# Splitting the query-key weights of a projection stage in two halves, with the parameter rows and the order of TensorE's work around it changed

## The diff under test

- `second_rows` is filled by SP, behind the router weights, and counted on `decay_in` (its final value goes from 144 to 176). Its four turns leave `turn_params` and become a job of their own, prm2, behind `mod_products(5)`, with a claim of a PSUM pair. The DVE copy is cut in two: columns 0 to 103 where it was, and the other 24 behind `split_lo("xc", 1)`.
- The transfer of unit qk is cut in two of 1 MB: k chunks 0 to 3 where it was, chunks 4 to 7 behind mod3.
- The splits of the column tiles 0, 1 and 2 of qk are cut in the same way, "qk0" and "qk1" (128x512 each in place of 128x1024); tile 3 stays whole and goes to the end of the group on both engines. On ACT two of the half splits stand ahead of the wait for the scales; on DVE the first stands ahead of `tokens_lo(0)`.
- On TensorE the three PSUM pairs are claimed at once, 14 fillers of the same kind as the first ones follow, and the order of the open products changes: chunk 0 with q0 and q1, mod1, chunk 1 with q0 and q1, chunks 0 and 1 with k0, mod3, then chunk 2 between the turns.

```diff
...
     jobs += ["mod1", "mod3", "modT1", "modT3", "q0", "q1", "k0", "alow", "k1", "la0"]
-    jobs += ["v0", "v1", "la1", "mod4", "v2", "mod9", "v3", "v4", "mod5", "ks0", "ks1", "modT4", "modT9", "la2"]
+    jobs += ["v0", "v1", "la1", "mod4", "v2", "mod9", "v3", "v4", "mod5", "prm2", "ks0", "ks1", "modT4", "modT9", "la2"]
     jobs += ["xc0", "xc1", "modT5", "xc2", "mod10", "xc3", "ks2", "modT10"]
...
 CHUNK_UNITS = ["qk", "v", "xc", "xv", "og", "xb"]
-SPLITS = [(name, j) for name in CHUNK_UNITS + ["wo0", "wo1"] for j in range(4)]
+QK_PARTS = {"qk0": slice(0, KC // 2), "qk1": slice(KC // 2, KC)}
+SPLITS = [(part, j) for part in QK_PARTS for j in range(3)] + [("qk", 3)]
+SPLITS += [(name, j) for name in CHUNK_UNITS[1:] + ["wo0", "wo1"] for j in range(4)]
...
         sums_back = [sem(f"sums_back{t}") for t in range(NT)]
-        p1_full = [sem(f"p1_full{i}") for i in range(7)]
+        p1_full = {i: sem(f"p1_full{i}") for i in sorted(set(PLACES))}
+        qk_low_in = sem("qk_low_in")
         w_full = [sem(f"w_full{i}") for i in range(TURNS)]
...
-        read_by = {"prm": [(param_ready, 1)], "alow": [(alow_ready, 1)], "pT": [(probsT_ready, 1)]}
+        read_by = {"prm": [(param_ready, 1)], "prm2": [(param_ready, 2)], "alow": [(alow_ready, 1)], "pT": [(probsT_ready, 1)]}
         for i, u in enumerate(MOD_ORDER):
...
                     src = w_in[0, :, IN_COLS[name]:IN_COLS[name] + 512]
-                sp.dma_start(p1w[place][:, :, :], src.rearrange("(k p) n -> p k n", p=P)).then_inc(p1_full[place], 16)
+                rows = QK_PARTS["qk0"] if name == "qk" else slice(0, KC)
+                sp.dma_start(p1w[place][:, rows, :], src.rearrange("(k p) n -> p k n", p=P)[:, rows, :]
+                             ).then_inc(qk_low_in if name == "qk" else p1_full[place], 16)
...
                 load_unit(n)
+            place, rows = unit_place("qk")[0], QK_PARTS["qk1"]
+            sp.dma_start(p1w[place][:, rows, :],
+                         w_in[0, :, IN_COLS["qk"]:IN_COLS["qk"] + 512].rearrange("(k p) n -> p k n", p=P)[:, rows, :]
+                         ).then_inc(p1_full[place], 16)
             sp.dma_start(w_tail[:, :, :], w_in[0, :, P_TOT - 2 * LR:].rearrange("(k p) n -> p k n", p=P)
...
                          w_router[0].rearrange("(h p j) n -> p h (j n)", p=P, j=4)).then_inc(decay_in, 16)
+            sp.dma_start(second_rows[0:4, :], b_mod[0, 512 * 6:512 * 10].rearrange("(u n) -> u n", n=512)).then_inc(decay_in, 16)
+            sp.dma_start(second_rows[4:6, :], g_norm2[0].rearrange("(u n) -> u n", n=512)).then_inc(decay_in, 16)
             load_unit(UNITS.index("v"))
...
                 act.dma_start(param_rows[r0:r0 + src.shape[0], :], src).then_inc(prm_in, 16)
-            act.dma_start(second_rows[0:4, :], b_mod[0, 512 * 6:512 * 10].rearrange("(u n) -> u n", n=512)).then_inc(prm_in, 16)
-            act.dma_start(second_rows[4:6, :], g_norm2[0].rearrange("(u n) -> u n", n=512)).then_inc(prm_in, 16)
...
+                rows = QK_PARTS[name] if name in QK_PARTS else slice(0, KC)
+                low = name == "qk0"
+                name = "qk" if name in QK_PARTS else name
                 place, turns = unit_place(name)
-                act.wait_ge(p1_full[place], 16 * (turns + 1))
+                act.wait_ge(*((qk_low_in, 16) if low else (p1_full[place], 16 * (turns + 1))))
                 if name[:2] == "wo":
...
                     act.wait_ge(job_done, job(CHUNK_JOBS[CHUNK_UNITS[CHUNK_UNITS.index(name) - 1]][j]) + 1)
-                a.activation(rounded(name)[:, :, tile(j)], p1w[place][:, :, tile(j)], ACT.Copy).then_inc(whi_ready, 1)
+                a.activation(rounded(name)[:, rows, tile(j)], p1w[place][:, rows, tile(j)], ACT.Copy).then_inc(whi_ready, 1)
...
             act.wait_ge(hT_high, NT)
+            split_hi("qk0", 0)
+            split_hi("qk0", 1)
             act.wait_ge(scale_ready, 1)
...
             tokens_hi(0)
-            split_hi("qk", 0)
             tokens_hi(1)
-            split_hi("qk", 1)
-            split_hi("qk", 2)
+            split_hi("qk0", 2)
             modulated(3)
...
             mod_row(1)
-            split_hi("qk", 3)
             mod_row(3)
+            for j in range(3):
+                split_hi("qk1", j)
             act.wait_ge(scale_ready, 2)
...
                 tokens_hi(k + 1)
+            split_hi("qk", 3)
...
             pp = result(dve, "prm")
-            v.tensor_copy(param[:, :], pp[:, 0:R_ALL + 24]).then_inc(param_ready, 1)
+            v.tensor_copy(param[:, 0:R_ALL], pp[:, 0:R_ALL]).then_inc(param_ready, 1)
...
                 splits[0] += 1
+                rows = QK_PARTS[name] if name in QK_PARTS else slice(0, KC)
+                name = "qk" if name in QK_PARTS else name
                 place = unit_place(name)[0]
                 dve.wait_ge(whi_ready, splits[0])
-                v.tensor_tensor(w_lo[place][:, :, tile(j)], p1w[place][:, :, tile(j)],
-                                rounded(name)[:, :, tile(j)].bitcast(F32), ALU.subtract).then_inc(wlo_ready, 1)
+                v.tensor_tensor(w_lo[place][:, rows, tile(j)], p1w[place][:, rows, tile(j)],
+                                rounded(name)[:, rows, tile(j)].bitcast(F32), ALU.subtract).then_inc(wlo_ready, 1)
...
             modulated(0)
+            split_lo("qk0", 0)
+            tokens_lo(0)
+            split_lo("qk0", 1)
+            tokens_lo(1)
             modulated(2)
-            tokens_lo(0)
-            split_lo("qk", 0)
-            tokens_lo(1)
-            split_lo("qk", 1)
-            split_lo("qk", 2)
+            split_lo("qk0", 2)
             tokens_lo(2)
             tokens_lo(3)
-            split_lo("qk", 3)
             modulation(1)
...
             modulated(4)
+            split_lo("qk1", 0)
+            tokens_lo(4)
+            split_lo("qk1", 1)
+            split_lo("qk1", 2)
             modulated(6)
-            for k in range(4, KC):
-                tokens_lo(k)
+            tokens_lo(5)
+            tokens_lo(6)
+            tokens_lo(7)
+            split_lo("qk", 3)
...
             split_lo("xc", 1)
+            pp = result(dve, "prm2")
+            v.tensor_copy(param[:, R_ALL:R_ALL + 24], pp[:, 0:24]).then_inc(param_ready, 1)
+            dve.wait_ge(param_ready, 2)
             modulation(4)
...
             dve.wait_ge(scale_ready, 3)
-            dve.wait_ge(decay_in, 144)
+            dve.wait_ge(decay_in, 176)
             for i in range(2):
...
             def turn_params():
-                pe.wait_ge(prm_in, 192)
+                pe.wait_ge(prm_in, 160)
                 pe.wait_ge(const_ready, 1)
                 pp = claim(pe, "prm")
-                turn(pp[:, 0:R_ALL], param_rows[:, :], ident[0:R_ALL, 0:R_ALL])
+                end(turn(pp[:, 0:R_ALL], param_rows[:, :], ident[0:R_ALL, 0:R_ALL]), "prm")
+
+            def turn_second_params():
+                pe.wait_ge(decay_in, 176)
+                pp = claim(pe, "prm2")
                 for j in range(4):
-                    ins = turn(pp[:, R_ALL + 6 * j:R_ALL + 6 * j + 6], second_rows[:, j:512:4], ident[0:6, 0:6])
-                end(ins, "prm")
+                    ins = turn(pp[:, 6 * j:6 * j + 6], second_rows[:, j:512:4], ident[0:6, 0:6])
+                end(ins, "prm2")
...
                 pe.wait_ge(mod_ready, 10)
-                pe.wait_ge(decay_in, 144)
+                pe.wait_ge(decay_in, 176)
                 pp = claim(pe, "rb")
...
                 pe.wait_ge(alow_ready, 1)
-                pe.wait_ge(decay_in, 144)
+                pe.wait_ge(decay_in, 176)
                 pp = claim(pe, f"la{h}")
...
             mod_turn(2)
-            opened = []
-            for j, name in enumerate(OPENED):
-                opened.append(claim(pe, name))
-                pe.wait_ge(wlo_ready, SPLITS.index(("qk", j)) + 1)
-                for k in range(2):
-                    pe.wait_ge(hT_ready, k + 1)
-                    project_rows(opened[j], "qk", j, (k,))
+            opened = [claim(pe, name) for name in OPENED]
+            for _ in range(14):
+                mm(opened[0][:, 0:P], ident[:, :], ident[:, :], start=True, stop=True)
+
+            def opened_rows(j, k):
+                pe.wait_ge(wlo_ready, SPLITS.index((("qk0", "qk1")[k // 4], j)) + 1)
+                pe.wait_ge(hT_ready, k + 1)
+                return project_rows(opened[j], "qk", j, (k,))
+
+            opened_rows(0, 0)
+            opened_rows(1, 0)
             mod_products(1)
-            pe.wait_ge(hT_ready, 3)
-            project_rows(opened[0], "qk", 0, (2,))
+            opened_rows(0, 1)
+            opened_rows(1, 1)
+            opened_rows(2, 0)
+            opened_rows(2, 1)
             mod_products(3)
-            project_rows(opened[1], "qk", 1, (2,))
+            opened_rows(0, 2)
             mod_turn(1)
+            opened_rows(1, 2)
             mod_turn(3)
-            project_rows(opened[2], "qk", 2, (2,))
-            pe.wait_ge(hT_ready, 4)
```

(9 more changed lines are left out.)

## What the kernel has to compute

```
mod = silu(c) @ w_mod + b_mod            # 6 x 1024 values for the latent tokens, and the same for the context
shift1, scale1, gate1, shift2, scale2, gate2 = split(mod, 6)
h = rmsnorm(x) * g_norm1 * (1 + scale1) + shift1
p = h @ w_in                             # columns xb, xc, xv (512 each), q, k (256 each), v, og (512 each), a_low (32)
x = x + gate1 * (mixer(p) @ w_out)       # gated conv and bidirectional gated linear attention
h = rmsnorm(x) * g_norm2 * (1 + scale2) + shift2
x = x + gate2 * expert_choice_moe(h)     # 16 SwiGLU experts, each takes its top tokens
y = rmsnorm(x) * g_final
```

## Where the time went without the edit

| | us |
|---|---|
| three runs | 904.09, 906.94, 907.39; median 906.94 |
| profiled execution, its own time | 906.17 |
| its span | 904.4 |
| PE busy in the span | 870.7 (96%) |
| DVE, ACT, POOL busy | 286.8, 225.6, 84.2 |
| data moved | 272.36 MB, mean 301 GB/s |

### Its profile

One profiled execution on the slowest core, in us unless ns is written; L12 is line 12 of the kernel. 1 busy time (PEld: TensorE's weight loads), 2 busy tenths in 40 slices (PEclk: granted clock), 3 DMA queues, 4 the chain that ended last, 5 costly groups with the idle time before them and its releaser, 6 DMA issues.

```text
span 904.4 us, 14236 instructions
## 1 busy us (share of the span) xinstructions
PE 870.7 (96%) x6237; PEld 484.8 (54%) x6237; DVE 286.8 (32%) x584; ACT 225.6 (25%) x433; POOL 84.2 (9%) x87
## 2 busy tenths in 40 slices
PE   4799999999999999999999999999999999999994
PEld 4588899899998876333333333333333333333331
DVE  2456562859445655301101111101101101101224
ACT  4556553553233224101101101101101101100123
POOL 1000000000000013011011011011011011011012
PEclk9899999999999999999999999999999999999997
DMA  8843635342329338999999999999999999999963
GB/s 322 278 185 98 234 135 186 125 168 93 106 94 362 127 123 329 340 394 406 391 392 405 403 382 409 402 383 412 395 381 412 398 384 412 406 380 411 420 232 130
DMA packets 48560, 272.36 MB, mean 301 GB/s; under 512 B 6266, under 2 KB 8350, under 8 KB 36212
## 3 DMA queue, kind: packets, MB, share of 16 engines
q1 hardware_dynamic: 40744, 255.15, 71.7%
q0 software_dynamic: 6128, 10.89, 5.1%
q10 hardware_dynamic: 1628, 5.43, 1.5%
HBM read 257.95 MB, written 14.55 MB: 301 GB/s over the span
## 4 chain that ended last, share of the span: by engine, by line
PE 92%; ACT 3%; DVE 2%; issue 1%; POOL 1%; DMA 0%; ACTq 0%; POOLq 0%; DVEq 0%
PE pair L2104 25%; PE pair L1764 16%; PE pair L2134 13%; PE pair L2151 12%; PE pair L2162 6%; PE pair L1975 5%; PE pair L1704 2%; PE pair L1799 2%; PE pair L2065 1%; PE pair L1743 1%; PE pair L2119 1%; PE pair L1903 1%; PE pair L1988 1%; PE pair L1812 1%; PE pair L2125 1%
## 5 line engine op out<-in xcount | busy, mean ns | idle before, releaser
L2104 PE MATMUL pair<-ring,xT 128*64 128x512 f32 x1024 | 223.7, 594 | 0.3 <-ACT xT L1004 0.3
L2104 PEld LDWEIGHTS pair<-ring,xT 128*64 128x64 f32 x1024 | 72.1, 137 | 142.4 <-issue 142.1
L2134 PE MATMUL pair<-ring,xT 128*32 128x512 f32 x1024 | 116.5, 595 | 0.9 <-DVE xT L1574 0.9
L2151 PE MATMUL pair<-ring,aT 128*64 128x512 f32 x512 | 116.9, 598 | 0.0
L1026 ACT ACTIVATE act_l<-pair 128x512 f32<-128x512 f32 x16 | 9.6, 597 | 350.1 <-PE pair L2104 350.1
L1764 PE MATMUL pair<-hT_hi,w_hi 128*128 128x320 f32 x320 | 76.5, 321 | 4.9 <-DVE w_lo L1151 4.9
L1583 DVE TENSOR_TENSOR act_l<-act_l,pair 128x512 f32<-128x512 f32 x16 | 11.0, 686 | 207.9 <-ACT act_l L1026 207.9
L1764 PE MATMUL pair<-hT_lo,w_hi 128*128 128x320 f32 x320 | 74.1, 313 | 0.0
L1764 PE MATMUL pair<-hT_hi,w_lo 128*128 128x320 f32 x320 | 73.9, 312 | 0.0
L2134 PEld LDWEIGHTS pair<-ring,xT 128*32 128x32 f32 x1024 | 30.2, 109 | 73.1 <-issue 73.1
L2151 PEld LDWEIGHTS pair<-ring,aT 128*64 128x64 f32 x512 | 33.9, 136 | 58.0 <-issue 55.7
(11 more groups left out here) (293 smaller groups left out, 928.9 us busy)
## 6 DMA issues: line engine op xcount, KB each, us to landing
ring<-in_w_gate SPq DMA_DIRECT2D x32, 2048.0 KB, 30.2
ring<-in_w_up SPq DMA_DIRECT2D x32, 2048.0 KB, 20.2
ring<-in_w_down SPq DMA_DIRECT2D x32, 2048.0 KB, 24.1
p1w<-in_w_mod SPq DMA_DIRECT2D x12, 2048.0 KB, 10.3
p1w<-in_w_in SPq DMA_DIRECT2D x6, 2048.0 KB, 8.2
x_sb<-in_x_sample SPq DMA_DIRECT2D x8, 512.0 KB, 5.2
p1w<-in_w_out SPq DMA_DIRECT2D x2, 2048.0 KB, 7.9
hn<-xr ACTq DMA_DIRECT2D x5, 512.0 KB, 2.7
```

Of the source, the lines that this page charges most:

```text
L2104: ins = mm(ps[64 * n:64 * n + 64, :], xt[:, kk, 0:CAP_L], w[:, j, n * 512:(n + 1) * 512], start=kk == 0, stop=kk == KC - 1)
L2134: ins = mm(ctx_ps[32 * g:32 * g + 32, :], xt[:, kk, CAP_L:96], w[:, j, n * 512:(n + 1) * 512], start=kk == 0, stop=kk == KC - 1)
L2151: ins = mm(y_ps[0][r:r + 64, :], aT[:, j, 64 * fh:64 * fh + 64], wd[:, j, n * 512:(n + 1) * 512], start=fh == 0 and j == 0, stop=fh == 1 a ...
```

## On the chip

Run time stayed within half a per cent, down by 0.42%.

The changed kernel took 902.02 us (median of five, 901.03 to 902.79), the kernel before 906.37 (median of five, 904.09 to 907.39). The medians differ by 4.4 us. The ratio, estimated over all the runs and not from the two medians, is 0.9958 with a 95% interval of 0.9945 to 0.9971, which is a gain of 2.6 to 5.0 us. Forecast was 901.8, from a gain of 4.8. The profiled execution of the changed kernel was the slowest of its five: 902.79 with a span of 901.0, 3.4 us less than the 906.17 and 904.4 of before. So the sum came out nearly right. Some of its terms did not, and that is what the rest of this text is about.

The account below looks back on a forecast made before the run. TensorE was taken as the bound, with 92% of the span running through it. Terms 1.28 + 1.35 + 2.79 + 0.2 - 0.8 summed to 4.8 us, giving a forecast of 901.8 us, range 898.8 to 905.2.

Parts of the forecast that it names:

- The start: Chain up to the token turns: four turns fewer (0.59 us) and parameters landing 0.69 earlier; 1.28 us, between 0.6 and 2.6.
- The term 0.69: Awaited parameter transfer at the start: issued at 2.56, with the same 3.85 us it lands at 6.41, 0.69 us earlier.
- The gap: TensorE's wait before the first query-key product: half splits let it start at 32.30 instead of 33.65, 1.35 us.
- They fit in the 1.46 us that it idles there: ACT before the scales are ready: two half splits, about 0.6 us each, fit into its idle time.
- the first term: The gain of 1.28 us at the start; later times were kept from the trace and this subtracted at the end.
- The clock term: First 36 query-key product instructions: 5.36 us at full clock instead of 8.15, with the gap filled; 2.79 us.
- The moved turns: Job prm2 behind mod5: 0.59 us of turns plus 0.2 for modT4 waiting on DVE's copy; cost 0.8, between 0.6 and 1.5.
- What is late next: Token chunks 4 and 5 on TensorE: just in time, margin 0.1 to 0.8 us, waits up to 0.5 us possible.
- It passes on to the end: From the front to the kernel's end: the 4.8 us sum survives if nothing tied to fixed times becomes the bound.
- a stretch that gives back: Rival: a later stretch paced by DVE, ACT or a transfer (router's choice, experts' stream) absorbs half; 904.2 us, chance 0.08.
- a fall of the clock: Rival at the first query-key products: the clock falls all the same, taking back 2.79 us; 904.6 us, chance 0.12.
- Two of the prediction's own signs of being wrong: Clock row showing 0.50 anywhere behind 25 us; last expert starting less than 4 us earlier than in the old trace.

Follow-up runs that it names:

- the second experiment: Changed kernel with second rows on ACT, counted and turned as before the change, keeping only halves, orders and fillers: 902.87 us against 905.94, ratio 0.9960.
- the three fillers: Changed kernel with three more fillers in the wait for the gathered tokens ahead of the first expert: 900.44 us against 905.45, ratio 0.9949.

## Review

### Why the prediction was right

The total was right by terms that made up for each other, which is luck, and not by all of them being right. In the two profiled executions, in us:

| term | forecast | measured | from |
|---|---|---|---|
| start, up to the turns' end | 1.28 | 3.2 | 28.79 to 25.64 |
| gap up to the first product | 1.35 | 0.2 | 4.86 to 4.66 long |
| clock and order up to low rank | 2.99 | 3.1 | 29.74 to 26.61 long |
| moved turns | -0.8 | -0.6 | lead 6.5 to 5.9 |
| up to the first expert | 0 | -0.3 | lead 5.9 to 5.55 |
| clock at the first expert | 0 | -1.7 | 5.35 against 3.65 |
| behind it | 0 | -0.5 | lead 3.9 to 3.4 |
| sum | 4.8 | 3.4 | 906.17 to 902.79 |

The column of measured terms is one execution, the slowest of five. In the second profile of the same program (900.33) the leads are 6.5 us at low rank, 5.9 at the first xc product and 6.0 at the first expert, and 5.8 reach the end. The median gain of 4.4 lies between the two.

*The start* was mis-sized. The step that failed reads "I take 0.69, since the 3.85 us belong to the same queue at the same time". The same queue at the same time was the wrong likeness: the awaited transfer is issued 0.11 us ahead of the first token tile's, and the one it replaced 0.58 us behind it. The term 0.69 measured 2.90 (1.9 to 3.1 in the nine profiles of this start). The upper end of 2.6 for the whole start, set by the 2.5 us of the small `w_decay` transfers, was still below the 3.15 measured.

*The gap* was right under its own premise, and not in this profile of the kernel. "They fit in the 1.46 us that it idles there" holds with the late start (the product at 32.06 in the second experiment). With the early one the low half landed at 26.27, only as the scales became ready, and ACT's half splits delayed the tokens by just what they should have saved. Where it landed at 25.0 (the three fillers) the gap was 3.5 us long, as forecast, and TensorE lost 0.56 us of it to mod1. I had checked the high half and mod1 against the clock on the wall, but not the low half, and subtracted the first term as if transfers moved with it. The run with b_conv issued late shows the size of that: 2.8 us of start are worth 0.6 to 1.2 at low rank.

*The clock term* was right in mechanism and size: no product at 1.2 GHz, 12 in 1.99 us. *The moved turns* were right: 0.57 us for the turns and 0.1 waiting for DVE's copy. *What is late next* was right too: at chunks 4 to 7 no wait shows.

*"It passes on to the end"* failed in this execution, and held in the second profile. I had listed a stretch that gives back, but as pacing by DVE, ACT or a transfer, and a fall of the clock, but only in the first gap. What came was the second mechanism at the third place: the clock in the waits ahead of the first expert, 1.7 us in some executions. The last 0.5 us lie in the tail, behind the last products. The store of the last rows was issued 1.9 us behind its data in this profile and 0.9 in that of the kernel before. Over all profiles it was 1.3 to 1.9 in six, all of kernels with the halves, and 0.9 in the seven others, the changed kernel's second profile among them. I did not look into why. The 0.3 us on the way are one wait for the output weights (8.24 us of a transfer in the chain from 221.5), absent from the second profile of the same kernel.

Two of the prediction's own signs of being wrong appeared in this profile. The granted clock fell in the work behind 25 us (to 0.54 between 350 and 352), and the last expert began at 854.32 where it had begun at 858.23, 3.9 us earlier and not 4. In the second profile neither did (1.00 from 25 to 876 us; 852.16, 6.1 us earlier). So the number was right, while the way to it held only in some executions.

### What to carry to other kernels

Terms along one chain add only while the same thing paces all of them. When an early term is a gain in compute or waits, recheck the later terms against the landing times of the transfers, which do not move with it, and which scatter: here one landed 1.3 us apart in two executions of the same front. A small transfer's latency is read from a row with the same neighbours ahead of it, so look whether a big one is issued before or after it. And a kernel that arrives earlier can meet a fall of the clock in a wait that cost nothing before, here in four of the eight profiles of changed variants without added fillers there: look at the granted clock behind each group of short waits of TensorE, and take a second profile before a fall, or a gain of half a microsecond, is put down to the change.

### What the runs showed of the hardware that was not expected

- A transfer of 2 KB landed 1.6 us after its issue at 2.56 (1.4 to 2.6 over nine profiles) and 3.7 us after its issue at 3.21; the first 512 KB token transfer was issued at 2.67.
- The 1 MB of the low half landed 18.2 us after its issue in one execution and 16.8 in another with the same front, 26.27 and 25.0 on the clock of the span.
- The granted clock fell or held behind the same waits in two executions of one program (0.61 and 0.54 in the windows from 348 to 352 us, and 1.00 throughout), worth 1.7 us of the 2.5 between them.
- In the gap of 4.7 us without fillers the clock fell too. It was low from 27.2 to 34.0 us, and the 12 products in it took 3.54 us in place of 1.99. In the kernel before it was low from 32.6 to 39.5, and 36 products took 8.15 in place of 5.36. The price of one fall was 1.5 us in one and 2.8 in the other, by how much of the low stretch was work.
